# Hybrid RG-LRU and Hyena layer on eight cores: filter activations in two contiguous loads, decay factors made on the chip, four loads moved to later places

## The chip, the cores and the metric

One Trainium2 chip; the program runs on 8 cores, each with a matrix engine (TensorE, PE in the profile), VectorE (DVE), ScalarE (ACT), GpSimd (POOL) and SyncE (SP, which only issues transfers here), and its own 16 DMA engines. The metric is the device time of the slowest core in microseconds, as the median of several executions.

## The reference

One layer: an input projection, a group of gated linear recurrences (RG-LRU, both directions), a group of second-order long convolutions (Hyena), an output projection and a convolutional feed-forward network. The change touches the filter of the long convolution:

```python
def hyena_filter_fft(L, w1, b1, w2, b2, w3, freq):
    ...
    h = jnp.sin(fr[0] * (feats @ w1.astype(f32) + b1.astype(f32)))
    h = jnp.sin(fr[1] * (h @ w2.astype(f32) + b2.astype(f32)))
    h = (h @ w3.astype(f32)).reshape(L, HY_ORDER, 2, D_HY)
    ...
    h = h * jnp.exp(-t[:, None] * deltas[None, :])[:, None, None, :]
    ...
    return jnp.fft.rfft(circ, axis=0)
```

`h` before `w3` is the hidden activation of a small network over 2048 latent and 128 context positions (twice that many in the circular filter); the factor `exp(-t * deltas)` is the decay, one number for each position and channel.

## The kernel before

Three blocks follow each other: `in_proj` (projection, recurrences, hidden activations of the filter network), `hyena` (the long convolutions) and `tail`. Each block ends at a barrier of all five engines: no engine begins the next one before the last instruction of every engine's list in this one is through, and that of SP's list counts as through when its transfer is issued, not when it lands. In the trace the barrier after `in_proj` shows as line L360.

**The end of `in_proj`.** The hidden activations were stored to DRAM early (`hidden`, 64 x 4352 in two halves). Near the end the memory of the projection's inputs becomes free piece by piece and is reused under the name `early` for what `hyena` needs first. POOL clears the halves of `early["hidden"]` that must be zero (L982), then adds the recurrences' last states (L986, L991) and finishes the last unit (L998, L1002). SP issues in one list, in order: the decay factors of the first channel tile (L400, 128 x 4352), the weights w3 and a table (L401, L402), the hidden activations as four strided loads (L407, L408), then v, the tables and the context tables (L415), and last the stores of the recurrences' and the last units' results (L374, L471, L379, L389). DVE meanwhile scans the last recurrence (L739 to L773) and convolves the next to last unit (L714 to L731), whose result SP stores by L379.

**`hyena`.** It runs over 4 channel tiles with 2 orders each, 8 turns in all, after a beginning (`START`) that makes the first filter. The order of the steps in START and in a turn is written out by hand as a string, one token for a step: `t` taps (hidden activations times w3, DVE multiplies by the decay), `g` first half of the filter's Fourier transform, `h` its second half, `r f s b p k` the steps of the convolution, `C0` to `C4` the same for the context, `a A` the late modulation weights. Every engine walks the same string and takes its own part of each step. After `g` and after `f` the data is rearranged through DRAM: SP sends a batch (`_send`) and fetches it two batches later (`_fetch`), in order, from one list. `h0` needs all eight fetches of the filter, `s0` all eight of the convolution. In START, ACT also issues bulk loads at the tokens `L2` (two pieces of late weights, 0.5 MB each), `L1` (gates, 1.1 MB) and `L0` (the inverse table back1, 2 MB). In each turn M0 and M1 are places of bulk loads; M1 of an even turn loads the decay factors of the next channel tile (128 x 4352, 2.2 MB) and w3. POOL multiplies in `s` (L1606) and `k` (L1622).

Of the kernel before, what the change touches and what calls it, by code (L numbers as in the profile page):

```python
# [13 lines left out]
P = 128  # L14
# [49 lines left out]
FILLED = {"mlp": 3, "act_c": 5, "hyena": 9}  # L64
# [109 lines left out]
EARLY_LOADED = ["filter", "v", "first_table", "second_table", "ctx_rolled_table", "ctx_back_table", "back1_table", "gates"]  # L174
# [27 lines left out]
def in_proj(nc, sem, d, keep):  # L202


    with ExitStack() as ctx:
# [154 lines left out]
        with nc.Block() as block:  # L360
            @block.sync
            def _(sp):
# [34 lines left out]
                def load_filter_inputs():  # L397

                    loaded = early_loaded["filter"]
                    sp.dma_start(early["decay"], d["decay"][0]).then_inc(loaded, 16)  # L400
# [3 lines left out]
                    for way in range(2):  # L404
                        half = slice(way * HY_FH, way * HY_FH + HY_FH)
                        to, of = by_position(early["hidden"][half]), by_position(d["hidden"])
                        sp.dma_start(to[:, 0:32, half], of[:, 0:32, half]).then_inc(loaded, 16)  # L407
                        sp.dma_start(to[:, 32 + way], of[:, 32 + way]).then_inc(loaded, 16)  # L408

                def load_first_turn(names):  # L410

                    sp.wait_ge(result_stored, stored_before(N_IN - 2))
                    for name in names:
                        source = d["pre"][0] if name == "v" else d[name].rearrange("p g n -> p (g n)")
                        sp.dma_start(early[name], source).then_inc(early_loaded[name], 16)  # L415
# [60 lines left out]
            def _(act):  # L476
# [170 lines left out]
                for b in range(NB):  # L647
                    if b == 2:
                        act.wait_ge(hidden_stored, 32)
# [286 lines left out]
            def _(pool):  # L936
# [40 lines left out]
                pool.wait_ge(hidden_stored, 32)  # L977

                pool.wait_ge(x_gated, NB * CT)
                upper, lower = by_position(early["hidden"][HY_FH:]), by_position(early["hidden"][:HY_FH])  # L980
# [181 lines left out]
STEPS = {"r": "turn_rows", "f": "first", "s": "second", "b": "back1", "p": "turn_pairs", "k": "back2", "t": "taps", "g": "f_first",  # L1162
         "h": "f_second", "H": "f_second_late", "a": "ada", "A": "ada_turn"}
OTHERS = {"C0": "ctx_turn", "C1": "ctx_taps", "C2": "ctx_forward", "C3": "ctx_back", "C4": "ctx_filter", "M0": "bulk_middle",
          "M1": "bulk_last", "L0": "load_tables", "L1": "load_first_gates", "L2": "load_first_late"}


def in_order(text):
# [4 lines left out]
START = in_order("t0 t1 t2 g0 r0 t3 g1 g2 t4 g3 g4 t5 t6 g5 C1 t7 g6 r1 L2 g7 f0 L1 f1 f2 C4 f3 r2 h0 L0 f4 f5 h1 r3 "  # L1173
                 "f6 h2 h3 f7 h4 h5 h6 h7")
FIRST = in_order("C0 t0 g0 t1 C1 g1 C2 t2 t3 t4 M0 g2 g3 t5 a0 g4 A0 s0 t6 g5 s1 s2 s3 b0 t7 a1 s4 g6 b1 A1 s5 b2 s6 "
                 "g7 b3 s7 b4 b5 a2 A2 b6 b7 a3 M1 p0 p1 p2 p3 A3 k0 h0 p4 p5 k1 h1 p6 p7 C3 h2 h3 k2 C4 k3")
BOTH = in_order("r0 r1 f0 f1 f2 f3 t0 r2 C0 H4 t1 f4 f5 r3 H5 H6 f6 H7 f7 g0 C1 g1 t2 t3 C2 t4 g2 g3 M0 t5 g4 t6 a0 "
                 "s0 s1 A0 g5 t7 s2 s3 g6 b0 s4 a1 b1 s5 b2 s6 g7 b3 A1 s7 b4 b5 a2 b6 A2 b7 a3 p0 A3 p1 p2 p3 k0 p4 "
                 "C3 p5 h0 h1 k1 p6 M1 p7 h2 k2 C4 h3 k3")
# [15 lines left out]
def hyena(nc, sem, d, keep, finished):  # L1195


    with ExitStack() as ctx:
        def sb(name, shape, dt=F32):
# [12 lines left out]
        z = sb("hy_z", [P, T])  # L1212
        sent = sb("hy_sent", [P, 8, 4, P])
# [24 lines left out]
        filter_loaded, first_loaded, second_loaded, ctx_rolled_loaded, ctx_inv_loaded, back1_loaded, v_loaded, gates_loaded = (  # L1238
            early_loaded[q] for q in ("filter", "first_table", "second_table", "ctx_rolled_table", "ctx_back_table",
# [1253 lines left out]
```

## Time and profile before

| what | us |
|---|---|
| median of 3 runs (lowest to highest) | 1400.72 (1386.09 to 1404.84) |
| the profiled execution | 1403.6 |
| its span on the slowest core, 6 | 1401.8 |
| spans of the other cores | 1374.9 to 1394.8 |

The profile tells of core 6 unless another is named. Times in rows are from the start of its span. `in_proj` fills the span to 521, START runs from 533 to 588, the eight turns to some 1085, and `tail` to the end. A row of an engine ends with the idle time ahead of the instruction and what ended it; "PEq L360" is the matrix engine's own sequencer at the barrier.

### The profile page before, as it was taken

How to read it: one execution, taken by the hardware profiler on the slowest of the kernel's cores; microseconds unless marked ns; L12 is line 12 of the kernel's file. 1: busy time of each engine (PE TensorE's matmuls, PEld its weight loads, DVE VectorE, ACT ScalarE, POOL GpSimd, SP SyncE). 2: the span in 40 equal slices, each digit the busy share in tenths (PEclk: the TensorE clock that was granted, in tenths of full speed). 3: DMA queues.
4: the chain of work that ended last, by engine and by line, in shares of the span. 5: the costliest groups of instructions: out<-in, count | busy, mean ns of one | idle time of the engine just before them, and what ended most of it. 6: DMA issues, size and time to landing. Idle time of an engine off the chain costs nothing. (4 is left out here: it accounts for less than half of the span.)

```text
span 1401.8 us, 21063 instructions; the slowest of 8 cores (1374.9 to 1401.8 us)
## 1 busy us (share of the span) xinstructions
PE 1256.7 (90%) x7984; PEld 1066.8 (76%) x7984; DVE 898.9 (64%) x1460; ACT 712.2 (51%) x1272; POOL 405.9 (29%) x343
## 2 busy tenths in 40 slices
PE   5588999999999986599999998999878989999997
PEld 2376777777777674487869786878768879999996
DVE  5678469469469492445546644565443798999853
ACT  4563551542542742356757674666555445554541
POOL 4354323322332340031313212220214354232211
PEclk9689999999999997799999999999998899999999
DMA  8640021012011059865676857685743332444460
GB/s 262 182 155 31 16 72 69 15 61 73 22 57 63 21 128 266 251 205 182 197 220 194 227 170 222 185 238 152 231 135 98 144 105 88 142 147 151 155 206 33
DMA packets 125460, 195.17 MB, mean 139 GB/s; under 512 B 16622, under 2 KB 87662, under 8 KB 121710
## 3 DMA queue, kind: packets, MB, share of 16 engines
q1 hardware_dynamic: 116720, 158.63, 37.6%
q10 hardware_dynamic: 8640, 35.20, 8.0%
q8 instruction: 64, 1.05, 0.3%
q14 instruction: 36, 0.29, 0.1%
HBM read 146.63 MB, written 46.96 MB: 138 GB/s over the span
## 5 line engine op out<-in xcount | busy, mean ns | idle before, releaser
L1606 POOL TENSOR_TENSOR early<-early,home 128x512 f32<-128x512 f32 x64 | 85.3, 1337 | 312.6 <-ACT early L1554 312.4
L1875 PE MATMUL tail_banks<-tail_in_hi,tail_w_split 128*128 128x272 f32 (+1 forms) x656 | 148.8, 317 | 0.9 <-POOL tail_w_split L2055 0.9
L1055 PE MATMUL in_banks<-xh_rest,in_w_hi 128*128 128x512 f32 (+2 forms) x384 | 138.2, 360 | 0.0
L1055 PE MATMUL in_banks<-xl_rest,in_w_hi 128*128 128x512 f32 (+2 forms) x384 | 135.2, 352 | 0.0
L1055 PE MATMUL in_banks<-xh_rest,in_w_lo 128*128 128x512 f32 (+2 forms) x384 | 135.2, 352 | 0.0
L481 ACT ACTIVATE padded<-in_banks 128x384 f32<-128x384 f32 (+1 forms) x78 | 33.1, 468 | 164.0 <-PE in_banks L1055 74.4
L1875 PEld LDWEIGHTS tail_banks<-tail_in_hi,tail_w_split 128*128 128x128 f32 x656 | 112.6, 189 | 1.1 <-issue 1.0
L1875 PE MATMUL tail_banks<-tail_in_lo,tail_w_split 128*128 128x272 f32 (+1 forms) x328 | 103.9, 317 | 0.0
L1411 PE MATMUL conv_bank<-hy_spectrum,early 128*128 128x128 f32 x512 | 73.5, 296 | 23.1 <-DMA hy_spectrum<-swap_first_dram 21.2
L2146 DVE SCALAR_TENSOR_TENSOR ffn_hidden<-grid,tail_early,ffn_hidden 128x256 f32<-128x256 f32 x176 | 87.3, 496 | 10.5 <-ACT grid L2016 5.0
L1445 PEld LDWEIGHTS filter_bank<-early 128*128 128x128 f32 x512 | 64.8, 197 | 34.0 <-issue 26.8
L1673 DVE COPY home<-filter_bank 64x512 f32<-64x512 f32 x64 | 44.5, 695 | 66.9 <-ACT home L1566 41.2
L1411 PEld LDWEIGHTS conv_bank<-hy_spectrum,early 128*128 128x128 f32 x512 | 66.9, 207 | 26.6 <-issue 23.7
L1666 DVE TENSOR_TENSOR hy_by_channel<-filter_bank,early 128x512 f32<-128x512 f32 x64 | 44.0, 690 | 67.0 <-PE filter_bank L1445 62.0
L1457 PE MATMUL filter_bank<-f_spectrum,early 128*128 128x128 f32 x512 | 66.0, 279 | 20.9 <-issue 19.2
L1457 PEld LDWEIGHTS filter_bank<-f_spectrum,early 128*128 128x128 f32 x512 | 61.4, 194 | 26.0 <-issue 24.3
L1055 PE MATMUL in_banks<-xh_first,in_w_hi 128*128 128x512 f32 x160 | 71.2, 445 | 10.1 <-ACT y_own L489 5.5
L1445 PE MATMUL filter_bank<-early 128*128 128x128 f32 x512 | 69.1, 283 | 12.1 <-PEq L360 11.1
L1055 PEld LDWEIGHTS in_banks<-xl_rest,in_w_hi 128*128 128x128 f32 x384 | 72.3, 188 | 8.7
L1055 PEld LDWEIGHTS in_banks<-xh_rest,in_w_lo 128*128 128x128 f32 x384 | 72.2, 188 | 8.7
L1055 PEld LDWEIGHTS in_banks<-xh_rest,in_w_hi 128*128 128x128 f32 x384 | 72.2, 188 | 8.7
L140 POOL TENSOR_TENSOR in_w_hi<-in_w_whole,zero 128x1024 fp32r<-128x1024 f32 x20 | 46.3, 2316 | 110.4 <-PE in_banks L1055 83.1
(270 smaller groups left out, 3256.1 us busy)
## 6 DMA issues: line engine op xcount, KB each, us to landing
swap_f_first_dram<-hy_sent SPq DMA_DIRECT2D x64, 256.0 KB, 5.5
f_spectrum<-swap_f_first_dram SPq DMA_DIRECT2D x64, 256.0 KB, 4.8
swap_first_dram<-hy_sent SPq DMA_DIRECT2D x64, 256.0 KB, 3.8
hy_spectrum<-swap_first_dram SPq DMA_DIRECT2D x64, 256.0 KB, 4.9
tail_early<-w_up_in SPq DMA_DIRECT2D x29, 512.0 KB, 3.9
in_w_whole<-w_in_in SPq DMA_DIRECT2D x20, 512.0 KB, 3.6
home<-x_rows_in SPq DMA_DIRECT2D x17, 512.0 KB, 7.9
pre_dram<-in_result SPq DMA_DIRECT2D x8, 1088.0 KB, 5.4
```

What stands on the lines that cost most here:

```text
L140: nc.gpsimd.tensor_tensor(wb["hi"][:, u], wb["whole"][:], wb["zero"], ALU.add).then_inc(wb["hi_ready"], 1)
L481: last = nc.scalar.activation(padded[:, to:to + width], bank[:, first:first + width], ACT.Copy)
L1055: last = pe.matmul(by_tile(out, b), weight[:, u, k], in_block(first, rest, b, k), start=(k == 0 and j == 0), stop=(k == KM - 1 and j == 2))
L1411: last = pe.matmul(four(bank)[:, q], second_t[:, g], spectrum[:, g], start=True, stop=True)
L1445: last = pe.matmul(four(bank)[:, q], hidden[:, rt * P:rt * P + P], w3[:, f_order(order, turn)], start=True, stop=True)
L1457: last = pe.matmul(four(bank)[:, q], second_t[:, 4 * j + q], f_spectrum[:, 4 * j + q], start=True, stop=True)
L1606: nc.gpsimd.tensor_tensor(swapped[:, j % 2], swapped[:, j % 2], f_im[:, 4 * j:4 * j + 4], ALU.mult).then_inc(cross_ready, 1)
L1666: nc.vector.tensor_tensor(flat4(taps[:, j % 2]), filtered, flat4(decay[:, 4 * j:4 * j + 4]), ALU.mult).then_inc(out[stage], 1)
L1673: nc.vector.tensor_copy(to[64:128], filtered[64:128])
L1875: last = pe.matmul(out, weight[:, slot, i], value(k), start=(first and i == 0 and j == 0), stop=(final and i == tiles - 1 and j == 2))
L2146: last = nc.vector.scalar_tensor_tensor(out=lat, in0=grid[:, f % 2, dy:dy + OWN_LAT // GRID_W, dx:dx + GRID_W], scalar=tap_weight(f, dy, d ...
```

## The change

The hidden activations are stored with positions in another order (position m of row tile t at m x 34 + t), so that SP reads them back in two loads of 64 whole rows of 2176 numbers; the matrix engine then reads every 34th number as its weights. The decay factors are no longer loaded. POOL multiplies `times` (128 x 34) with `deltas` (128 x 128), both kept on the chip, in four parts (8, 8, 8 and 10 row tiles of 128), and ACT takes exp(-x) in place: once at the end of `in_proj` and again in turns 0, 2 and 4 (`E` on POOL after `s7`, `X` on ACT among the `k` steps). The late weights (token W0), back1 in two halves (L0, L1) and the gates of the first turn (G0) move behind `f7`, `h5`, `h7` and into the first turn behind `A0`. The semaphores follow.

```diff
@@ in_proj, SP
                     loaded = early_loaded["filter"]
-                    sp.dma_start(early["decay"], d["decay"][0]).then_inc(loaded, 16)
...
                     for way in range(2):
-                        half = slice(way * HY_FH, way * HY_FH + HY_FH)
-                        to, of = by_position(early["hidden"][half]), by_position(d["hidden"])
-                        sp.dma_start(to[:, 0:32, half], of[:, 0:32, half]).then_inc(loaded, 16)
-                        sp.dma_start(to[:, 32 + way], of[:, 32 + way]).then_inc(loaded, 16)
+                        at = slice(way * POS_HALF, way * POS_HALF + POS_HALF)
+                        sp.dma_start(early["hidden"][way * HY_FH:way * HY_FH + HY_FH, at], d["hidden"][:, at]).then_inc(loaded, 16)
...
+                for to, of in ((keep["times"], d["filter_times"]), (keep["deltas"], d["filter_deltas"][0])):
+                    sp.dma_start(to[:], of).then_inc(hidden_stored, 16)
@@ in_proj, ACT (ahead of last_unit)
+                for n, part in enumerate(DECAY_PARTS):
+                    act.wait_ge(filled, FILLED["hyena"] + n + 1)
+                    to = by_position(early["decay"])[:, part]
+                    nc.scalar.activation(to, to, ACT.Exp, scale=-1.0).then_inc(early_loaded["filter"], 4)
                 last_unit()
@@ in_proj, POOL
-                for n, part in enumerate((upper[:, :33, :HY_FH], upper[:, 32, HY_FH:], lower[:, :32, HY_FH:], lower[:, 33])):
+                for n, part in enumerate((early["hidden"][HY_FH:, :POS_HALF], early["hidden"][:HY_FH, POS_HALF:])):
                     nc.gpsimd.memset(part, 0.0).then_inc(filled, 1)
                     pool.wait_ge(filled, FILLED["act_c"] + n + 1)
+                for part in DECAY_PARTS:
+                    to = by_position(early["decay"])[:, part]
+                    nc.gpsimd.tensor_tensor(to, keep["times"][:, part].unsqueeze(2).broadcast_to(to.shape),
+                                            keep["deltas"][:].unsqueeze(1).broadcast_to(to.shape), ALU.mult).then_inc(filled, 1)
                 pool.wait_ge(scanned, 12 * CT)
@@ hyena
+DECAY_PARTS = [slice(8 * j, 8 * j + 8 + (j == 3) * (ROW_TILES - 32)) for j in range(4)]
...
-START = in_order("t0 t1 t2 g0 r0 t3 g1 g2 t4 g3 g4 t5 t6 g5 C1 t7 g6 r1 L2 g7 f0 L1 f1 f2 C4 f3 r2 h0 L0 f4 f5 h1 r3 "
-                 "f6 h2 h3 f7 h4 h5 h6 h7")
+START = in_order("t0 t1 t2 g0 r0 t3 g1 g2 t4 g3 g4 t5 t6 g5 C1 t7 g6 r1 g7 f0 f1 f2 C4 f3 r2 h0 f4 f5 h1 r3 f6 h2 h3 "
+                 "f7 W0 h4 h5 L0 h6 h7 L1")
...
-                engine.dma_start(decay[:], d["decay"][ct]).then_inc(decay_loaded, 16)
...
-                            last = pe.matmul(four(bank)[:, q], hidden[:, rt * P:rt * P + P],
+                            last = pe.matmul(four(bank)[:, q], hidden[:, rt:POS:ROW_TILES],
                                              w3[:, f_order(order, turn)], start=True, stop=True)
...
+                    elif stage == "decay":
+                        if order == 0 and ct + 1 < CT:
+                            act.wait_ge(exponents_ready, 4 * ct + j + 1)
+                            part = decay[:, DECAY_PARTS[j]]
+                            nc.scalar.activation(part, part, ACT.Exp, scale=-1.0).then_inc(decay_ready, 1)
...
+                    if stage == "exponents":
+                        if order == 0 and ct + 1 < CT:
+                            if j == 0:
+                                pool.wait_ge(deltas_loaded, 16 * ct + 16)
+                                pool.wait_ge(out["taps"], ct * 16 + 16)
+                                pool.wait_ge(out["ctx_taps"], ct * 2 + 2)
+                            part = decay[:, DECAY_PARTS[j]]
+                            nc.gpsimd.tensor_tensor(part, times[:, DECAY_PARTS[j]].unsqueeze(2).broadcast_to(part.shape),
+                                                    deltas[:].unsqueeze(1).broadcast_to(part.shape),
+                                                    ALU.mult).then_inc(exponents_ready, 1)
```

POOL's list at the end of `in_proj`, from the clearing of the hidden activations' halves on; before:

```order
L982 MEMSET early 64x33x64 [waits hidden_stored,rg_x_gated,in_beside_done,in_block_done]
L982 MEMSET early 64x64 [waits filled]
L982 MEMSET early 64x32x64 [waits filled]
L982 MEMSET early 64x128 [waits filled]
L986 TENSOR_TENSOR home<-home 128x384 [waits rg_scanned,filled]
L986 TENSOR_TENSOR home<-home 128x18
```

The same place of POOL's list now, with `times` and `deltas` as the operands of the new products:

```order
L984 MEMSET early 64x2176 [waits hidden_stored,rg_x_gated,in_beside_done,in_block_done]
L984 MEMSET early 64x2176 [waits filled]
L988 TENSOR_TENSOR early<-times,deltas 128x1024 [waits filled]
L988 TENSOR_TENSOR early<-times,deltas 128x1024 x2
L988 TENSOR_TENSOR early<-times,deltas 128x1280
L992 TENSOR_TENSOR home<-home 128x384 [waits rg_scanned]
L992 TENSOR_TENSOR home<-home 128x18
```

Two clearing instructions stand where four stood, and four products come in ahead of the wait for the scans.

SP's list of the filter's inputs at the end of `in_proj` (`mlp_w` is w3), of which the last two come a second time; before:

```order
L400 DMA early<-decay_in 128x4352 [waits in_beside_done,in_block_done]
L401 DMA early<-mlp_w_in 128x256
L402 DMA early<-filter_first_table_in 128x128
L407 DMA early<-hidden_dram 64x32x64 [waits filled]
L408 DMA early<-hidden_dram 64x128
```

The same place of SP's list now:

```order
L400 DMA early<-mlp_w_in 128x256 [waits in_beside_done,in_block_done]
L401 DMA early<-filter_first_table_in 128x128
L405 DMA early<-hidden_dram 64x2176 [waits filled]
L405 DMA early<-hidden_dram 64x2176
L412 DMA early<-pre_dram 128x2176 [waits in_result_stored]
```

The load of the decay is gone, and the hidden activations take two issues, not four.

ACT's list in START around the last filter batch (`hy_sent<-filter_bank` is `g7`, `hy_sent<-conv_bank` an `f`); before:

```order
L1310 DMA early<-w_ada_late_in 128x1024
L1310 DMA wada_late<-w_ada_late_in 128x1024
L1544 ACTIVATE hy_sent<-filter_bank 128x512 [waits f_first_mm]
L1538 ACTIVATE hy_sent<-conv_bank 128x512 [waits f_sent0_done,first_mm]
L1276 DMA early<-pre_dram 128x2176
L1538 ACTIVATE hy_sent<-conv_bank 128x512 [waits f_sent1_done,first_mm]
```

ACT's list now from the last `f` of START on (`home<-filter_bank` is an `h`):

```order
L1559 ACTIVATE hy_sent<-conv_bank 128x512 [waits f_sent7_done,first_mm]
L1328 DMA early<-w_ada_late_in 128x1024
L1328 DMA wada_late<-w_ada_late_in 128x1024
L1583 ACTIVATE home<-filter_bank 64x512 [waits f_second_mm]
L1584 ACTIVATE home<-filter_bank 64x512
```

The late weights are issued behind `f7` (and the inverse table's halves, L1323, behind `h5` and `h7`); the gates (`pre_dram`) are no longer issued in START.

## Rows read from the trace of the kernel before

**Rows 1.** PE's waits, 440 to 640 us: us in total, times, longest.

```profile
PE filter_bank L1457 <- issue: 19.2, 1, 19.2
PE filter_bank L1445 <- PEq L360: 11.1, 1, 11.1
```

**Rows 2.** Busy time by stretch: PE, PEld, DVE, ACT, POOL, clock, DMA share, GB/s.

```profile
555.00:574.00 19.00, 0.17 (x1) 0.20 (x2) 0.00 (x0) 2.75 (x9) 0.00 (x0) 0.55 0.82 251
```

**Rows 3.** SP's timeline: start, us of the issue, what.

```profile
509.89 10.99 SPq L408 DMA_DIRECT2D early<-hidden_dram  x1
...
530.77 1.42 SPq L389 DMA_DIRECT2D pre_own_dram<-home  x2
```

**Rows 4.** DVE's timeline at the end of in_proj.

```profile
506.47 2.42 DVE L739 SCALAR_TENSOR_TENSOR home<-home 128x2176 f32<-128x2176 f32 x1 [0.28 <-ACT home L571]
...
528.39 1.44 DVE L731 SCALAR_TENSOR_TENSOR in_result<-wrapped,params,in_result 128x8 f32<-128x8 f32 x4
```

**Rows 5.** PE's timeline: t0, h0 of START, s0 of turn 0.

```profile
532.63 4.73 PE L1445 MATMUL filter_bank<-early 128*128 128x128 f32 x24 [11.12 <-PEq L360]
...
573.83 2.05 PE L1457 MATMUL filter_bank<-f_spectrum,early 128*128 128x128 f32 x8 [19.20 <-issue]
...
602.08 1.14 PE L1411 MATMUL conv_bank<-hy_spectrum,early 128*128 128x128 f32 x8
```

**Rows 6.** ACT's timeline: the eviction of g7.

```profile
550.88 0.60 ACT L1544 ACTIVATE hy_sent<-filter_bank 128x512 f32<-128x512 f32 x1 [0.28 <-PE filter_bank L1449]
```

**Rows 7.** DMA issues of 547 to 575: count, KB, median us to landing.

```profile
f_spectrum<-swap_f_first_dram SPq DMA_DIRECT2D x8, 256.0 KB, 6.4
swap_f_first_dram<-hy_sent SPq DMA_DIRECT2D x5, 256.0 KB, 11.3
```

**Rows 8.** DMA issues of 612 to 621, in turn 0.

```profile
f_spectrum<-swap_f_first_dram SPq DMA_DIRECT2D x4, 256.0 KB, 4.5
swap_f_first_dram<-hy_sent SPq DMA_DIRECT2D x2, 256.0 KB, 2.3
```

**Rows 9.** POOL's timeline at the end of in_proj.

```profile
503.31 4.19 POOL L982 MEMSET early<- 64x2112 f32 x4 [6.38 <-PE in_norm_banks L1067]
...
526.27 3.10 POOL L1002 TENSOR_TENSOR home<-home 128x514 f32<-128x514 f32 x2
```

**Rows 10.** POOL's instructions by form, whole run: busy, mean ns.

```profile
L940 POOL TENSOR_TENSOR home<-home 128x2176 f32<-128x2176 f32 x4 | 19.6, 4892 | 75.0 <-ACT home L557 75.0
```

**Rows 11.** DVE's six scans (L773) in two stretches: us busy.

```profile
487.00:498.00 11.00, 9.67 (x6) 1.00 0.00 0
511.00:519.00 8.00, 5.86 (x6) 1.00 1.01 282
```

**Rows 12.** POOL's five products L945 in two stretches: us busy.

```profile
406.00:413.00 7.00, 5.43 (x5) 1.00 0.18 48
487.00:498.00 11.00, 9.42 (x5) 1.00 0.00 0
```

**Rows 13.** PE's timeline in turn 0: back1, then turn_pairs, which reads every 32nd number.

```profile
618.54 1.95 PE L1419 MATMUL conv_bank<-early,hy_spectrum 128*128 128x128 f32 x16
...
624.51 2.04 PE L1427 MATMUL conv_bank<-ident,hy_by_channel 128*128 128x128 f32 x16 [0.21 <-ACT hy_by_channel L1557]
```

**Rows 14.** The page's costliest groups: the taps, and s with its waits.

```profile
L1445 PE MATMUL filter_bank<-early 128*128 128x128 f32 x512 | 69.1, 283 | 12.1 <-PEq L360 11.1
...
L1411 PE MATMUL conv_bank<-hy_spectrum,early 128*128 128x128 f32 x512 | 73.5, 296 | 23.1 <-DMA hy_spectrum<-swap_first_dram 21.2
```

**Rows 15.** POOL's timeline: the first k of turn 0.

```profile
629.92 1.30 POOL L1622 TENSOR_TENSOR hy_z<-early 128x512 f32<-128x512 f32 x1 [8.55 <-DVE early L1654]
```

**Rows 16.** DMA issues of 577 to 588: count, KB, median us to landing.

```profile
early<-back_table_in ACTq DMA_DIRECT2D x1, 2048.0 KB, 11.5
...
hy_spectrum<-swap_first_dram SPq DMA_DIRECT2D x2, 256.0 KB, 10.2
```

**Rows 17.** ACT's timeline in turn 0: the first h, behind the p steps.

```profile
630.42 0.59 ACT L1562 ACTIVATE home<-filter_bank 64x512 f32<-64x512 f32 x1 [2.52 <-PE filter_bank L1457]
```

More of the change, by code:

```diff
@@ L62 @@
 LAT, CTX = 0, 1
[L64 removed]
+FILLED = {"mlp": 3, "act_c": 5, "hyena": 7}
 ADA_EARLY = 2 * D_MODEL
@@ L173 @@
 assert EARLY_AT["ctx_tmp"].stop <= EARLY_WORDS
-EARLY_LOADED = ["filter", "v", "first_table", "second_table", "ctx_rolled_table", "ctx_back_table", "back1_table", "gates"]
+EARLY_LOADED = ["filter", "v", "first_table", "second_table", "ctx_tables", "back1_table", "gates"]
 HALF_ROW = GRID_W // 2
@@ L1301, in load_for_tail, with loads @@
                     load_piece(engine, d, keep, keep["w_whole"], n)
-            def loads(engine, stage, ct, order, turn):
-                if stage == "load_tables":
-                    engine.dma_start(back1_t[:], d["back1_table"]).then_inc(back1_loaded, 16)
+            def loads(engine, stage, j, ct, order, turn):
+                if stage == "load_table":
+                    part = slice(16 * j, 16 * j + 16)
+                    engine.dma_start(back1_t[:, part], d["back1_table"][:, part]).then_inc((back1_loaded, back1_rest_loaded)[j], 16)
                 elif stage == "load_first_gates":
@@ L1318, in loads @@
                         load_v(engine, ct + 1)
+                        if ct + 2 < CT:
+                            load_deltas(engine, ct + 2)
                     else:
@@ L1414, in batch @@
                         pe.wait_ge(slots_ready, turn * 8 + j + 1)
-                        if turn == 0 and j == 0:
-                            pe.wait_ge(back1_loaded, 16)
+                        if turn == 0 and j % 4 == 0:
+                            pe.wait_ge((back1_loaded, back1_rest_loaded)[j // 4], 16)
                         for q in range(4):
@@ L1526, in batch @@
                     if stage.startswith("load_") or stage.startswith("bulk_"):
-                        loads(act, stage, ct, order, turn)
+                        loads(act, stage, j, ct, order, turn)
                     elif stage == "turn_rows":
@@ L2300, in context_tables, with context_rows @@
     return forward.transpose(1, 0, 2, 3), np.stack([back_re, back_im], 1)
+MASKED_TIME = 1000.0
+def context_rows(tile):
+    m = np.arange(P)
+    return 64 * tile + m % 64 + SEQ_CTX * (m // 64)
 def filter_tables():
@@ L2318, in filter_tables @@
         angle = omega[:, None] * bands[None, :]
-        feats[:, rt * P:rt * P + P] = np.concatenate([t[:, None], np.cos(angle), np.sin(angle)], 1).T
-        row = np.exp(-t[:, None] * deltas[None, :])
-        row[n == length] = 0.0
-        decay[:, :, rt, :] = row.reshape(P, CT, P).transpose(1, 0, 2)
-    return feats, decay
+        feats[:, m * ROW_TILES + rt] = np.concatenate([t[:, None], np.cos(angle), np.sin(angle)], 1).T
+        times[:, rt] = np.where(n == length, f32(MASKED_TIME), t)
+    return feats, times, np.tile(deltas.reshape(CT, 1, P), (1, P, 1))
 def build(nc, d):
@@ L2457, in layout @@
         "w_down": units(w_down[0]).reshape(KM, P, 2, HALF_KF, P).transpose(0, 2, 1, 3, 4),
-        "ident": np.eye(P, dtype=f32), "feats": feats, "decay": decay,
+        "ident": np.eye(P, dtype=f32), "feats": feats,
+        "filter_times": times, "filter_deltas": deltas,
         "filter_first_table": filter_first.astype(f32), "second_table": second.astype(f32), "back1_table": back1.astype(f32),
-        "ctx_forward_table": ctx_forward.astype(f32),
+        "ctx_forward_table": np.stack([ctx_forward.transpose(1, 0, 2, 3).reshape(2 * P, 2, P)[context_rows(tile)]
+                                       for tile in range(2)], 1).astype(f32),
     }
```

67 lines of the change are left out of this document (38 added, 29 removed).

## The prediction

> **What bounds the kernel now.** I read the cores first: all do the same work, and the slowest, core 6, sets the time; its span is 1401.8 us and its execution 1403.6. Then the matrix engine's waits: between 440 and 640 us it stands still twice for long, 11.1 us ahead of the first taps and 19.2 us ahead of the first `h` [rows 1]. Outside these two it is the engine that works almost all the time, and the change touches just this stretch, so the question is what ends each wait.
>
> The first wait ends at the barrier, not at a load. PE's own sequencer is named [rows 1, 5], and PE starts at 532.63. The last to arrive is SP, whose last issue ends at 530.77 + 1.42 = 532.2 [rows 3]. SP could not be earlier by much: it waits for DVE's last instruction, which ends at 528.39 + 1.44 = 529.8 [rows 4], and for POOL's, at 526.27 + 3.10 = 529.4 [rows 9]. So DVE's chain from 506.47 on, scans and then the convolution, sets the start of the taps. SP's 10.99 us at the hidden activations [rows 3] lie ahead of that and cost nothing by themselves.
>
> The second wait ends with a transfer that stood in a queue. ACT has evicted the last filter batch at 550.88 + 0.60 = 551.5 [rows 6]; h0 starts at 573.83 [rows 5], 22.3 us later, while the DMA engines are busy 0.82 of the time and PE does nothing [rows 2]. A send took 11.3 us to land and a fetch 6.4 [rows 7]; in turn 0, with no bulk load beside them, 2.3 and 4.5 [rows 8]. The backlog is the decay, the tables, the late weights and the gates.
>
> **The change part by part.**
>
> *Backlog gone.* The decay (2.2 MB) is not loaded, late weights and gates (2.1 MB) and back1 (2 MB) come after f7. What is left (hidden activations, v, second table, some 4.5 MB) is issued from 507 on and has the time to the barrier to land. Then g7 to h0 is one issue, a send, an issue, a fetch: 0.4 + 2.3 + 4.5 = 7.2 us [rows 8] instead of 22.3, or -15.1. The other bound has the latencies of turn 0 with a bulk load beside them, 10.2 us for a fetch [rows 16]: 12.9, or -9.4. I take -15.1, as no bulk load is left beside this chain. Next late is PE's own work: r2 ends some 3 us after g7, so about 4 us of waiting stay. That is long enough to leave the clock at its lower level when h0 starts, as now [rows 2], so I book nothing for the clock.
>
> *POOL's four products ahead of the scans.* They cover 4352 numbers a partition; a product of 2176 takes 4.89 us alone [rows 10], so 9.8 us. They can start when the clearing ends, at 503.31 + 4.19 = 507.5 [rows 9] (two clearings of the same total size replace four), which is in the middle of DVE's chain [rows 4]. There the two engines get in each other's way: six scans take 9.67 us in a stretch where POOL multiplies, 5.86 where it does not [rows 11], and POOL's five products 9.42 against 5.43 [rows 12]. So 5.43 us of POOL's work delayed DVE by 3.8, or 0.70 us for each. Here POOL's next product is always ready, and before the long scan DVE has five short or middling instructions between which one can slip, so up to 1.0. I take 0.85: 9.8 x 0.85 = +8.3, bounds 6.9 and 9.8. Behind DVE wait SP's last stores, POOL's sum of the states (the same wait for the scans), and by the barrier everyone. SP gives back a little, since its issues no longer stand in a full queue: -0.3. The barrier moves by +8.0.
>
> *ACT's four exponentials* come after the last eviction of the next to last unit, by estimate 1.2 us each (twice the 0.60 of 512 columns [rows 6]), 5 in all. Each follows its product, so the last ends soon after the last product, by estimate 1 to 2 us later than ACT is free for the last unit now. The last unit's three taps and POOL's sums follow, but POOL is held by the scans anyway until some 526, so this costs nothing; without that cover it would be +2 at the barrier.
>
> *START after h0.* W0 and back1 (3 MB) are now issued just when the sends and fetches of `f` finish. s0 comes 28.3 us after h0 [rows 5]; PE's work between the two does not change. The fetches that s0 needs should land with some us to spare, so 0. If that cover fails, see the second rival. The gates have 30 us until the first `k`.
>
> *Every 34th number as weights.* Nothing in the trace has this stride. The nearest row is turn_pairs, which reads every 32nd: 16 matmuls take 2.04 us against 1.95 for 16 with contiguous weights [rows 13], 6 ns each. With 512 matmuls of the taps [rows 14]: +3.1, if each lies on PE's path. The lower bound is 0.
>
> *The turns.* In turns 0, 2 and 4 POOL's products follow `s7` and take 9.8 us; POOL is idle there for 8.55 us before the first `k` [rows 15], and the second `k` comes late enough for the rest, so 0. If the first product gets ahead of DVE's last `s` sum, it holds back a `b` by 2.4 us: 3 turns, up to +7. ACT's exponentials of 1.1 us fit into its gaps, such as 2.52 us ahead of the first `h` [rows 17]. The decay's loads leave the turns; PE's waits there, 21.2 us in all in the s steps [rows 14], are mostly in turns in which gates and v are loaded, not the decay: 0, lower bound -3. The two small loads early in `in_proj` stand in SP's list ahead of a wait for rows: 0.
>
> Sum for the profiled execution: -15.1 + 8.0 + 3.1 = -4.0, so 1399.6. The median of the runs is 2.9 below that execution (1400.7 against 1403.6), so the forecast is **1397 us**, no change that could be told: about 2% is what a measurement of this kernel can tell from none.
>
> **The rivals.**
>
> *POOL's products do not hold DVE.* If the lock of [rows 11, 12] is only one of large operands in the same tile, or if DVE's instructions win, the barrier stays, and -15.1 + 3.1 = -12.0 leaves 1389. For it: SP would then even be earlier. Against it: both engines lost in that stretch, and by nearly all of the other's work (5.86 + 5.43 = 11.3 us of work took 9.8).
>
> *The backlog moves into the end of START.* This one ends slower. Place: the fetches of `f` behind W0, L0 and L1. Price: 2 MB of bulk took 11.5 us, and a fetch beside it 10.2 [rows 16]; 3 MB in its place make some 17 us, starting when f7 is evicted, 12 us after h0. It decides when the last fetch lands more than 28.3 us after h0: 12 + 17 = 29, and in the worst order, a send and a fetch both behind it, 35, so s0 up to 7 us late: 1397 + 7 = 1404. Against it: ACT's and SP's transfers interleave, and the bulk now starts after the sends 0 to 6 are out.
>
> *Weights with a stride load slowly.* The Trainium skill, SBUF — State Buffer, in the note on cachelines under "Door 1: The DMA port swizzle", says that an access which leaves a 16-byte line pays a penalty, and here each number lies in another line. As a mechanism of this kernel: if reading takes as long as a second load, each of the 512 matmuls of the taps, which take some 0.12 us each (1.95 / 16 [rows 13]), comes 0.12 later, which is +62 in place of 3.1 and gives 1456; from 0.06 on it is over 2%. The row of turn_pairs, whose numbers lie as far apart, shows 0.006; by that row the rule costs little here.
>
> **How the numbers follow.** Forecast, 1391 to 1402: 0.45. Products that do not hold DVE, 1383 to 1391: 0.25. Backlog moved, or the `b` steps held in three turns, 1402 to 1411: 0.22. Slow weights, 1425 or more: 0.04. The rest, 0.04, is split between faster by over 2% (below 1373) and some other loss. The runs of the kernel before lie 19 us apart, so the cases blur at their ends. The range 1384 to 1408 leaves out the slow weights and the ends of the neighbours. By 2%: faster 0.02, no change 0.93, slower 0.05.
>
> **What would show it.** In the profile of the changed kernel: the four products at about 508 with DVE's L739, L746 and small steps stretched between them, scans ending near 526 instead of 518; the taps starting near 541 instead of 532.6; sends and fetches in START of 2 to 5 us; the wait ahead of h0 about 4 us and h0 near 567; s0 of turn 0 near 595 with no wait; taps at 6 ns more each. The prediction is wrong if the taps start before 536 or after 545, if h0 waits over 10 us, if s0 of turn 0 waits for a fetch, or if the turns, from s0 of turn 0 to the last, are over 8 us longer or shorter than before.

## The result and the profile after

The changed kernel is slower: the ratio of its time to that of the kernel before is 1.048, with a 95% interval of 1.036 to 1.060; its profiled execution took 1452.75 us, its span 1451.0 on core 7, the slowest. The forecast was 1397. Ratios in this text compare executions in the faster of the program's two states; the changed kernel's took 1452.75, 1467.12 and 1467.63 us, so the profiled one is the fastest of them.

The table compares stage lengths, each from a core's first matmul of one stage to that of the next ("turn 0" is from its s0 to s0 of turn 1). Each number is the median of the eight cores, so that one core's luck does not count; "end" is the median span. The last three columns are experiments told further down.

| stage (us) | before | after | tiles in order | tables first | tables first, ACT's decay |
|---|---|---|---|---|---|
| last input matmul to t0 | 10.4 | 17.7 | 17.7 | 17.7 | 10.5 |
| t0 to h0 | 38.8 | 32.9 | 26.1 | 32.4 | 33.4 |
| h0 to s0 of turn 0 | 28.4 | 34.9 | 35.9 | 28.5 | 28.7 |
| turn 0 | 62.5 | 72.6 | 65.4 | 63.5 | 63.4 |
| turn 1 | 61.1 | 68.6 | 61.1 | 61.0 | 61.1 |
| turn 2 | 61.8 | 70.6 | 63.1 | 63.1 | 63.2 |
| turns 3 to 6, mean | 62.0 | 67.0 | 61.7 | 61.8 | 61.7 |
| turn 7 to the tail | 36.0 | 40.8 | 36.8 | 37.2 | 37.1 |
| tail | 311.4 | 317.3 | 311.9 | 312.1 | 312.0 |
| end | 1379.3 | 1445.4 | 1386.5 | 1384.7 | 1375.8 |

First come the matrix engine's waits in the changed kernel, as in [rows 1]: us in total, times, longest.

```profile
PE filter_bank L1466 <- PEq L360: 17.7, 1, 17.7
...
PE filter_bank L1478 <- issue: 4.9, 1, 4.9
PE conv_bank L1440 <- DVE hy_spectrum L1679: 4.1, 3, 1.6
...
PE conv_bank L1432 <- DMA hy_spectrum<-swap_first_dram: 1.9, 1, 1.9
```

The wait ahead of h0 fell from 19.2 to 4.9, that ahead of t0 grew from 11.1 to 17.7, and the waits of s for its fetches nearly went (21.2 to 1.9, [rows 14]). The engine waits less than before and still ends later, so the loss must be in its work. The page of the profile shows where among its costliest groups (busy us, mean ns of one, then idle time). These are the weight loads of the taps in the kernel before, and then their weight loads and their matmuls in the changed one.

```profile
L1445 PEld LDWEIGHTS filter_bank<-early 128*128 128x128 f32 x512 | 64.8, 197 | 34.0 <-issue 26.8 <-DVE hy_by_channel L1666 7.1 <-DVE home L1674 0.2
```

```profile
L1466 PEld LDWEIGHTS filter_bank<-early 128*128 128x128 f32 x512 | 130.3, 339 | 36.8 <-issue 27.9
...
L1466 PE MATMUL filter_bank<-early 128*128 128x128 f32 x512 | 132.4, 407 | 17.7 <-PEq L360 17.7
```

The same 512 matmuls were 69.1 us in [rows 14]: 63.3 us more, 0.124 each. A weight load takes 339 ns instead of 197. The engine's timeline of the changed kernel says the same (start, length): the 24 taps at the start of START took 4.73 us in [rows 5].

```profile
537.50 6.09 PE L1466 MATMUL filter_bank<-early 128*128 128x128 f32 x24 [17.69 <-PEq L360]
...
544.74 2.10 PE L1466 MATMUL filter_bank<-early 128*128 128x128 f32 x8
...
571.02 2.04 PE L1478 MATMUL filter_bank<-f_spectrum,early 128*128 128x128 f32 x8 [4.86 <-issue]
...
606.00 1.14 PE L1432 MATMUL conv_bank<-hy_spectrum,early 128*128 128x128 f32 x8
```

The group at 544.74, eight taps in 2.10 us, took 1.06 before. The transposes of pairs read every 32nd number as weights, and their weight loads stay at the 199 ns of the kernel before:

```profile
L1448 PEld LDWEIGHTS conv_bank<-ident,hy_by_channel 128*128 128x128 f32 x256 | 33.7, 199 | 3.8 <-ACT hy_by_channel L1578 3.8
```

At the end of the first block DVE's timeline is to be read against [rows 4]. Three of the instructions that matter took this long in the kernel before:

```profile
508.93 2.42 DVE L746 TENSOR_TENSOR home<-home 128x2176 f32<-128x2176 f32 x1
511.27 0.16 DVE L751 TENSOR_TENSOR injected<-home,params 128x8 f32<-128x8 f32 x1
...
511.69 0.23 DVE L758 SCALAR_TENSOR_TENSOR home<-injected,params,home 128x8 f32<-128x8 f32 x1
```

In the changed kernel the same steps, and then POOL's four products that stand beside them, are these:

```profile
504.72 2.43 DVE L742 SCALAR_TENSOR_TENSOR home<-home 128x2176 f32<-128x2176 f32 x1 [0.25 <-ACT home L570]
507.19 4.00 DVE L749 TENSOR_TENSOR home<-home 128x2176 f32<-128x2176 f32 x1
511.11 1.86 DVE L754 TENSOR_TENSOR injected<-home,params 128x8 f32<-128x8 f32 x1
513.07 1.84 DVE L758 TENSOR_TENSOR home<-home,params 128x8 f32<-128x8 f32 x2
514.83 2.31 DVE L761 SCALAR_TENSOR_TENSOR home<-injected,params,home 128x8 f32<-128x8 f32 x1
```

```profile
505.57 11.52 POOL L988 TENSOR_TENSOR early<-times,deltas 128x1024 f32<-128x1024 f32 x4
```

Beside the four products four DVE instructions take 1.6 to 2.1 us longer each than before; those on eight numbers take 1.8 to 2.3 us instead of about 0.2. That is 7 us, and the barrier moved by 7.3.

The sends and fetches of START now land as quickly as in a turn of the kernel before [rows 8]; in [rows 7] they took 11.3 and 6.4 us. These are the DMA issues from 538 to 572 (count, KB, median us):

```profile
swap_f_first_dram<-hy_sent SPq DMA_DIRECT2D x8, 256.0 KB, 2.0
f_spectrum<-swap_f_first_dram SPq DMA_DIRECT2D x8, 256.0 KB, 4.0
```

The last turn and the tail contain no taps, and yet on cores 2, 3, 6 and 7 they are together 12 to 17 us longer than before. These are core 7's last turn and tail in the kernel before (columns as in [rows 2]):

```profile
1027.00:1067.00 40.00, 33.59 (x271) 32.05 (x267) 15.64 (x30) 19.35 (x36) 12.39 (x14) 0.84 0.28 94
1067.00:1379.00 312.00, 294.78 (x1900) 287.16 (x1900) 250.38 (x407) 144.09 (x293) 94.39 (x127) 0.97 0.41 131
```

And these are its stretches in the changed kernel, where the tail starts at 1130:

```profile
1090.00:1130.00 40.00, 35.72 (x254) 34.78 (x254) 13.57 (x30) 18.54 (x34) 13.51 (x14) 0.70 0.25 72
1130.00:1440.00 310.00, 305.69 (x1898) 297.93 (x1898) 243.08 (x398) 143.97 (x291) 95.20 (x124) 0.92 0.40 128
```

The granted clock was 0.70 and 0.92 of full speed, a mixture of its levels 1.2 and 2.4 GHz, while the engine was busy for 35.7 of 40 and 305.7 of 310 us.

### The profile page after: what moved, and what is told of

Its sections match the earlier page's. It is cut to its first block and busy times, and to the rows that moved or that the text cites. A ratio compares the mean times of both kernels' runs of the same rounds, so it can differ in the third digit from the quotient of the medians.

```text
span 1451.0 us, 21101 instructions; the slowest of 8 cores (1429.0 to 1451.0 us)
## 1 busy us (share of the span) xinstructions
PE 1335.5 (92%) x7984; PEld 1150.9 (79%) x7984; DVE 912.1 (63%) x1460; ACT 731.6 (50%) x1290; POOL 441.1 (30%) x357
## 5 line engine op out<-in xcount | busy, mean ns | idle before, releaser
L1466 PEld LDWEIGHTS filter_bank<-early 128*128 128x128 f32 x512 | 130.3, 339 | 36.8 <-issue 27.9
L1911 PE MATMUL tail_banks<-tail_in_hi,tail_w_split 128*128 128x272 f32 (+1 forms) x656 | 152.6, 323 | 0.4 <-POOL tail_w_split L2091 0.4
L1466 PE MATMUL filter_bank<-early 128*128 128x128 f32 x512 | 132.4, 407 | 17.7 <-PEq L360 17.7
L1911 PEld LDWEIGHTS tail_banks<-tail_in_hi,tail_w_split 128*128 128x128 f32 x656 | 116.5, 196 | 0.7 <-issue 0.6
L1565 ACT ACTIVATE hy_sent<-filter_bank 128x512 f32<-128x512 f32 x64 | 38.0, 597 | 103.9 <-PE filter_bank L1470 103.4
L1679 DVE TENSOR_TENSOR hy_spectrum<-hy_spectrum,early 128x512 f32<-128x512 f32 x64 | 61.6, 962 | 33.5 <-POOL early L1642 32.9
L1440 PEld LDWEIGHTS conv_bank<-early,hy_spectrum 128*128 128x128 f32 x512 | 63.8, 195 | 13.8 <-issue 13.2
L698 DVE COPY padded<-padded 128x2 f32<-128x2 f32 x27 | 15.1, 568 | 94.9 <-ACT padded L480 94.6
```

The lines of the kernel that those rows point to most:

```text
L1440: last = pe.matmul(four(bank)[:, q], spectrum[:, g], back1_t[:, g], start=True, stop=True)
L1466: last = pe.matmul(four(bank)[:, q], hidden[:, rt:POS:ROW_TILES], w3[:, f_order(order, turn)], start=True, stop=True)
L1565: nc.scalar.activation(sent[:, j].rearrange("p q c -> p (q c)"), filtered, ACT.Copy).then_inc(out[stage], 1)
L1679: nc.vector.tensor_tensor(spectrum[:, 4 * j:4 * j + 4], spectrum[:, 4 * j:4 * j + 4], swapped[:, j % 2], ALU.add).then_inc(slots_ready, 1)
L1911: last = pe.matmul(out, weight[:, slot, i], value(k), start=(first and i == 0 and j == 0), stop=(final and i == tiles - 1 and j == 2))
```

## The experiments

Two explanations are set against each other. Theory W: the taps' weights take nearly twice as long to load because of their stride. Rival D: the new work of POOL and ACT, or their traffic, slows the matrix engine.

### Tiles in order: the stride undone

```diff
-        feats[:, m * ROW_TILES + rt] = np.concatenate([t[:, None], np.cos(angle), np.sin(angle)], 1).T
+        feats[:, rt * P + m] = np.concatenate([t[:, None], np.cos(angle), np.sin(angle)], 1).T
...
-                        sp.dma_start(early["hidden"][way * HY_FH:way * HY_FH + HY_FH, at], d["hidden"][:, at]).then_inc(loaded, 16)
+                        sp.dma_start(to[:, :, half], of[:, :, half]).then_inc(loaded, 16)
...
-                             last = pe.matmul(four(bank)[:, q], hidden[:, rt:POS:ROW_TILES],
+                             last = pe.matmul(four(bank)[:, q], hidden[:, rt * P:rt * P + P],
```

> The changed kernel with one part undone: the hidden activations stand in the order of row tiles again, so the taps read 128 neighbouring numbers as weights, and the two loads fetch them in pieces of 64 numbers; two clearings, POOL's products, ACT's exponentials and the moved loads stay. Theory W (the weights' stride costs): a taps' weight load falls from 339 ns to some 195, the taps' busy time from 132 to 69 us, each turn is 7.5 to 8 us shorter, and the span goes from 1451 to about 1388 (512 x 0.123 us = 63 less), 8 to 12 us below the kernel before. Rival D (the new work on POOL and ACT in the turns, or their traffic in the same memory, slows the matrix engine's loads): the taps stay above 300 ns and the span above 1440. The start of the taps stays at 535 to 538 by both.

The ratio to the kernel before is 1.004 (0.998 to 1.010), and the slowest core's span is 1397.3 instead of 1451.0. The taps' weight loads (min, median, max in ns) are quick again:

```profile
L1468 PEld LDWEIGHTS filter_bank<-early x512: 186/192/334, 537.9 to 987.3; 128*128 128x128 f32 x171
```

W holds and D falls, since POOL's and ACT's new work is all still there. START and turns 0 to 6 are 49 us shorter than in the changed kernel, not 63: some 14 us of the slow loads had only filled time in which the engine would have waited, as the next run shows from the other side. The expected gain over the kernel before did not come: h0 to s0 of turn 0 is 7.5 us longer than there, and turns 0, 2 and 4 are 2.9, 1.3 and 1.2 us longer. Both were on the prediction's list at zero. These are two waits of the slowest core, 6, and then the transfers behind the first of them (issues from 572 to 593; count, KB, median us):

```profile
PE conv_bank L1434 <- DMA hy_spectrum<-swap_first_dram: 16.0, 4, 9.8
...
PE conv_bank L1442 <- DVE hy_spectrum L1681: 4.9, 4, 1.6
```

```profile
early<-back_table_in ACTq DMA_DIRECT2D x2, 1024.0 KB, 13.9
...
hy_spectrum<-swap_first_dram SPq DMA_DIRECT2D x4, 256.0 KB, 13.6
```

The last fetches that s0 needs take 13.6 us (median) beside the late weights and the inverse table.

### The kernel before with the stride alone

```diff
-                             last = pe.matmul(four(bank)[:, q], hidden[:, rt * P:rt * P + P],
+                             last = pe.matmul(four(bank)[:, q], hidden[:, rt:POS:ROW_TILES],
```

> The kernel before with nothing changed but the weights of the taps, which are every 34th number of the hidden activations (so the taps multiply other positions than they should; the decay, loads, order and engines' lists are as before). Theory W: taps at about 339 ns a weight load, 63 us more in all, so about 1460 us against 1396, ratio 1.045. Rival D: no change, within 1%.

The ratio is 1.023 (1.016 to 1.031), half of what I expected. The weight loads are as slow as in the changed kernel, and the wait of s for its fetches, 21.2 us on the slowest core in [rows 14], is almost gone on the slowest core of this run:

```profile
L1445 PEld LDWEIGHTS filter_bank<-early x512: 316/341/345, 527.5 to 1025.2; 128*128 128x128 f32 x171
```

```profile
PE conv_bank L1411 <- DMA hy_spectrum<-swap_first_dram: 1.6, 1, 1.6
```

So W holds again: the stride alone costs 48 us in the median core (1427.3 against 1379.3), about the 49 above. The slower taps give the transfers time, so a part of the 63 us only replaces waits. It replaces most on the cores that waited most, and these had set the time before: core 6, the slowest there, loses 25 us.

### Which strides, and which operations

```diff
+                        tap_stride = 34 if turn is None else (32, 33, 16, 8, 4, 2, 1)[turn]
...
+                             last = pe.matmul(four(bank)[:, q], hidden[:, rt:rt + (P - 1) * tap_stride + 1:tap_stride],
...
+                            pair_stride = (32, 31, 30, 28, 24, 16, 8, 2)[turn]
```

> The changed kernel with another stride of the taps' weights in each turn, so that they read other positions than they should: 34 in START, then 32, 33, 16, 8, 4, 2, 1 in turns 0 to 6. The transposes of pairs of turn 0 to 7 read every 32nd, 31st, 30th, 28th, 24th, 16th, 8th and 2nd number. Looked at: the mean duration of a weight load and the distance between them, by stride. Theory W1 (any stride beyond a 16 byte line costs): 339 ns for strides 4 and more, about 190 to 200 for 1, something between for 2. Theory W2 (multiples of 32 numbers or powers of two are quick, as the transposes of before at 32): 32, 16, 8 near 195 and 33 and 34 at 339, and transposes at 31, 30 and 28 at 339 too. Theory W3 (a transpose loads its weights in another way than a matmul): all strides of the taps from 2 or 4 on slow, the transposes quick at every stride.

The taps' weight loads of START and turns 0 to 6, strides 34, 32, 33, 16, 8, 4, 2, 1 in that order (min, median, max in ns):

```profile
L1468 PEld LDWEIGHTS filter_bank<-early x64: 317/342/344, 536.4 to 558.6; 128*128 128x128 f32 x64
L1468 PEld LDWEIGHTS filter_bank<-early x64: 293/312/332, 584.4 to 614.3; 128*128 128x128 f32 x64
L1468 PEld LDWEIGHTS filter_bank<-early x64: 303/326/330, 655.6 to 689.2; 128*128 128x128 f32 x64
L1468 PEld LDWEIGHTS filter_bank<-early x64: 291/311/313, 735.0 to 765.3; 128*128 128x128 f32 x64
L1468 PEld LDWEIGHTS filter_bank<-early x64: 312/335/338, 804.6 to 835.7; 128*128 128x128 f32 x64
L1468 PEld LDWEIGHTS filter_bank<-early x64: 308/329/332, 874.6 to 905.5; 128*128 128x128 f32 x64
L1468 PEld LDWEIGHTS filter_bank<-early x64: 192/197/201, 944.6 to 968.7; 128*128 128x128 f32 x64
L1468 PEld LDWEIGHTS filter_bank<-early x64: 186/192/192, 1006.4 to 1030.1; 128*128 128x128 f32 x64
```

The step lies between stride 2 (197 ns) and stride 4 (329 ns), and there is nothing special about 32 or powers of two: all strides from 4 on take 311 to 342 ns. The transposes of pairs at strides 31, 28 and 2 (turns 1, 3 and 7):

```profile
L1449 PEld LDWEIGHTS conv_bank<-ident,hy_by_channel x32: 197/200/284, 709.9 to 721.1; 128*128 128x128 f32 x32
...
L1449 PEld LDWEIGHTS conv_bank<-ident,hy_by_channel x32: 193/206/258, 853.4 to 863.1; 128*128 128x128 f32 x32
...
L1449 PEld LDWEIGHTS conv_bank<-ident,hy_by_channel x32: 196/207/262, 1109.5 to 1116.8; 128*128 128x128 f32 x32
```

The transposes are quick at every stride, as W3 says, and W2 falls.

The Trainium skill, Advanced Engine Details and Errata, "SBUF Cachelines", says that a line has 16 bytes and that two accesses must fall into one to hide the memory's latency. At stride 2 two 4-byte numbers share 16 bytes and at stride 4 one stands alone: the taps agree (197 against 329 ns), the transposes do not (200 ns at stride 31 on this core, up to 216 on others). The same holds of the note that the prediction cited, in the Trainium skill, SBUF — State Buffer, under "Door 1: The DMA port swizzle": it was borne out for matmuls and not for transposes.

### The pairs by an ordinary matmul

```diff
-                            last = pe.transpose(four(bank)[:, q], flat[:, g:4096:32], ident[:])
+                            last = pe.matmul(four(bank)[:, q], flat[:, g:4096:32], ident[:], start=True, stop=True)
```

> The kernel before with one operation changed: the transposes of pairs (every 32nd number as weights, the identity moving) are ordinary matmuls with the identity. The result is the same product in two passes instead of one, so 512 weight loads instead of 256. Theory W3 (a transpose loads strided weights without the penalty, a matmul does not): a weight load takes some 311 ns, as the taps' at a stride of 32, and a pitch of some 0.22 us. Rival (what was special is the tile or the place of these numbers, not the operation): some 200 ns, as the transposes.

```profile
L1427 PEld LDWEIGHTS conv_bank<-ident,hy_by_channel 128*128 128x128 f32 x512 | 115.3, 312 | 3.8 <-ACT hy_by_channel L1557 3.8
```

The load takes 312 ns in the same tile, place and stride where the transpose takes 199, so it is the operation that matters. An ordinary matmul also needs two passes here, 512 loads instead of 256, and what in the operation makes the difference is not shown. The profiled execution took 1495 us.

### The first decay by ACT

```diff
                 last_unit()
+                for rt in range(ROW_TILES):
+                    last = nc.scalar.activation(early["decay"][:, rt * P:rt * P + P], keep["deltas"][:], ACT.Exp,
+                                                scale=keep["times"][:, rt:rt + 1])
...
-                for part in DECAY_PARTS:
-                    to = by_position(early["decay"])[:, part]
-                    nc.gpsimd.tensor_tensor(to, keep["times"][:, part].unsqueeze(2).broadcast_to(to.shape),
-                                            keep["deltas"][:].unsqueeze(1).broadcast_to(to.shape), ALU.mult).then_inc(filled, 1)
```

> As the kernel with tiles in order, and the first decay factors are made by ACT alone, 34 instructions exp(scale x deltas) of 128 numbers after its last unit; POOL's four products at the end of the first block are left out, those in the turns stay. Theory L (POOL's products slow DVE's chain, which moves the barrier): DVE's chain is short again, the scans end 5 to 6 us earlier, and the taps start at 529 to 533 instead of 535 to 538; the run is 5 to 7 us faster than with tiles in order. Rival M (the barrier waits for something else that came with the change, such as ACT's last unit or SP's list): taps still start at 535 or later. If ACT's 34 instructions take over 0.35 us each, they end after the barrier and would take part of the gain back.

DVE's chain is as in the kernel before again (its second instruction takes 2.42 us, not 4.00), but t0 came 14.6 us after the last input matmul, not 10.4. On core 0 ACT's exponentials end at 527.7, and t0 is at 528.0.

```profile
517.64 10.04 ACT L673 ACTIVATE early<-deltas,times 128x128 f32<-128x128 f32 x34
```

L holds for DVE, but ACT became the new last arrival and took over half of the gain. The 5 to 7 us that were expected did not come: the median core's span is 1389.2 against 1386.5 with tiles in order, and the profiled execution took 1401.6 us. Cores 6 and 7 are long in turns 0 and 1. On core 7 turn 1 takes 73.4 us instead of 61, with the matrix engine busy and its clock low (columns as in [rows 2]):

```profile
665.00:737.00 72.00, 71.71 (x486) 60.84 (x484) 34.32 (x63) 42.04 (x78) 11.69 (x12) 0.78 0.50 157
```

### The tables at the start of START

Both runs have tiles in order and `START = in_order("L0 L1 W0 t0 t1 t2 ...")`. The second also leaves the first decay to ACT, with 12 exponentials ahead of the last unit's gates and 22 behind it.

> The kernel with tiles in order (contiguous weights), but the inverse table's two halves and the late weights are issued at the very start of START, ahead of t0, instead of behind f7, h5 and h7. Theory B (these loads stood ahead of the fetches that s0 of turn 0 needs; h0 to s0 was 35.9 us in the median core, 28.4 in the kernel before): h0 to s0 falls back to 28 to 30, no wait of s0 in turn 0; 3 MB at some 250 GB/s take 12 us and are through before most sends, so t0 to h0 grows by 0 to 4 from 26.1. Net 4 to 7 us faster than with tiles in order. Rival (the loads only move the wait to h0, since sends and fetches of the filter then stand behind them): t0 to h0 grows by 7 or more and the total stays.

The ratio is 1.002 (0.998 to 1.006). As B says, s0 lost its wait (28.5 us from h0, as before), but h0 comes 6.3 us later; its wait is 11.9 us on core 6. So the rival is right about the sum: the median core gained 1.8 us over tiles in order, not the expected 4 to 7.

> As the kernel with the tables first, and the first decay factors are made by ACT alone, 12 of its 34 exponentials in its idle time ahead of the last unit's gates and 22 behind its last unit; POOL's four products at the end of the first block are left out. With 34 behind the last unit the barrier came 14.6 us after the last input matmul, since ACT's 10 us ended 4 us after SP's last store; before 10.4, with POOL's products 17.7. Theory L (POOL's products beside DVE's chain were the 7.3 us): barrier back to 10 to 11.5, and with the tables first the median core is 10 to 14 us shorter than with tiles in order, some 1373 to 1378, and the run about 1380 to 1390, 0.5 to 1.5% below the kernel before. Rival: the barrier stays above 13.

```diff
+                    act.wait_ge(filled, FILLED["hyena"])
+                    first_decay(0, 12)
                     act.wait_ge(wb["block_done"], blocks_before(N_IN))
...
                 last_unit()
+                first_decay(12, ROW_TILES).then_inc(early_loaded["filter"], 16)
```

The barrier is back at 10.5 us. The median core is 8.9 us shorter than with the tables first and POOL's products, and 10.7 us shorter than with tiles in order. The ratio to the kernel before is 0.994 (0.992 to 0.997), a gain of 0.6%: clear of the noise, but small. The slowest core waits 10.9 us ahead of h0 behind the tables:

```profile
PE filter_bank L1481 <- issue: 10.9, 1, 10.9
PE filter_bank L1469 <- PEq L360: 10.5, 1, 10.5
```

### The tables spread further

This run changes the last kernel: L0 alone stands ahead of t0, W0 behind `f7`, L1 behind `A0` and G0 behind `b3` of turn 0.

> As the kernel with the tables first and the decay made by ACT (median core: t0 to h0 33.4 us, h0 to s0 28.7), but only the first half of the inverse table is issued ahead of t0; the late weights follow f7, the second half of the table comes behind A0 of the first turn and its gates behind b3. Theory B (what is issued ahead of a send or fetch in the 12 us before it delays it by its own size over some 250 GB/s): with 1 MB instead of 3 at the start, t0 to h0 falls to 26 to 29, and 1 MB behind f7 leaves h0 to s0 at 28 to 31; 3 to 6 us faster in the median core. Rival (the bytes only move on and hold the filter's sends of the first turn, so the first turn grows by as much): s0 to s0 of the first turn rises from 63.4 to 67 or more and the sum stays.

The ratio is 0.995 (0.992 to 0.998), no better. As B says, t0 to h0 fell to 27.4 and h0 to s0 stayed at 28.6; as the rival says, turn 0 grew from 63.4 to 70.7. On the slowest core an `h` now waits for its fetches:

```profile
PE filter_bank L1481 <- DMA f_spectrum<-swap_f_first_dram: 6.2, 1, 6.2
```

There are 3 MB of late weights and inverse table to load between the barrier and the middle of turn 0, and each of the three arrangements that were tried costs 6 to 8 us.

### POOL's products in the turns

This run changes the kernel with tiles in order: the tokens `E` stand behind the `p` steps and among the first `k`, and the first product waits for the last `b` step.

> The kernel with tiles in order, but in turns 0, 2 and 4 POOL's products for the next decay wait until the last back1 step of the turn is through, two stand ahead of the first k and one each behind the first and second. In the kernel with tiles in order the matrix engine waited 4.9 us in five b steps behind DVE's sums, 0.7 before, and turns 0, 2 and 4 were 2.9, 1.3 and 1.2 us longer than before. Theory H (a product that starts ahead of DVE's last sums of s holds them back by up to 1.6 us): these waits fall to about 1 us, and the three turns are 1 to 2 us shorter. Rival (the products cost the turns by slowing DVE wherever they stand, or k comes late): waits move to other lines, and the turns stay.

```diff
+                                pool.wait_ge(out["back1"], turn * 8 + 8)
```

The wait of b behind DVE's sums fell from 4.9 to 0.7 us, but the transposes that read k's products wait instead, as the line below shows for the slowest core. Turns 0, 2 and 4 are 66.4, 63.9 and 62.3 us against 65.4, 63.1 and 63.3 with tiles in order: turn 4 is shorter, but the three together are not. The ratio is 1.006 (1.003 to 1.010). H was right about the hold and wrong about its worth.

```profile
PE conv_bank L1415 <- POOL hy_z L1661: 4.2, 3, 2.1
```

This run changes the kernel with the tables first and ACT's decay: ACT makes the decays of the turns too, and POOL's products are gone.

> As the kernel with the tables first and the decay made by ACT, and in turns 0, 2 and 4 ACT makes the next decay alone too (34 exponentials in four groups among the k steps, 0.295 us each, so 6 us more of ACT in such a turn than its four long ones); POOL's products are gone altogether. Theory H (POOL's products hold DVE's last sums of s, so five b steps wait 4.9 us): these waits fall to below 1 us, and turns 0, 2 and 4 fall to 62 to 62.5 us from 63.4, 63.2 and 63.1. Rival (ACT's groups of 2.4 us hold its evictions of h and k, and the waits appear there): the turns stay at 63 or grow.

```diff
+                            for rt in range(DECAY_PARTS[j].start, DECAY_PARTS[j].stop):
+                                last = nc.scalar.activation(decay[:, rt], deltas[:], ACT.Exp, scale=times[:, rt:rt + 1])
```

The ratio is 1.007 (1.002 to 1.011), and turns 0, 2 and 4 take 67.6, 68.0 and 68.3 us instead of some 63, so the rival is right. ACT's groups hold back its own evictions, here those of the rows that f reads, for which the matrix engine waited 7.0 us in all on the slowest core of the run that this one changes:

```profile
PE conv_bank L1423 <- ACT early L1556: 19.0, 9, 5.1
```

## Why the prediction was wrong, point by point

- **Every 34th number as weights: the step that failed.** It booked 6 ns for each of 512 matmuls, +3.1 us, from the row of the pairs [rows 13]. Measured were 124 ns each, 63 us of work, of which 48 to 49 lengthened the run of the median core. The row that I took was nearest in stride, but it was a transpose, and a transpose does not pay what an ordinary matmul pays. The sign that the prediction named for such a loss came: from s0 of turn 0 to the last the changed kernel is some 46 us longer.
- **The rest of the distance.** Between the changed kernel and tiles in order lie 59 us (1445.4 against 1386.5). Beside the 49 in START and turns 0 to 6, 9 lie in the last turn and the tail, which have no taps, at a lower clock on four of the cores. No run shows that these are the stride's: the kernel before with the stride alone has 37.2 and 311.4 us there, and the run with ACT's first decay, which has no stride, lost as much in one turn at a clock of 0.78. In the changed kernel cores 2, 3, 6 and 7 lost this time, in that run cores 6 and 7. What set the clock stays open.
- **The third rival.** It had the mechanism, and I gave it 0.04 because of that row. That its time, 1456, lies so near is partly luck: of its +62 only 48 to 49 showed, and the low clock and the two steps that were booked at zero made up for the difference. Its bound for a loss of 2% should also have been 0.07 us for each matmul, not 0.06.
- **Backlog gone.** Forecast -15.1, bounds -15.1 and -9.4; measured -12.7 (38.8 to 26.1 with tiles in order). The wait that stays, 4.9, was put at 4. Right.
- **POOL's products ahead of the scans.** Forecast +8.0, bounds 6.9 and 9.8; measured +7.3, and 7.2 of it gone when ACT took them over in two parts. Right, and the rival of 1389 falls. The scans ended at 523.2, some 3 us sooner than forecast: DVE's chain started 1.75 us sooner on this core, and it was held for 7.0 us instead of 8.3.
- **ACT's four exponentials.** Forecast 0. They took 4.12 us, and no row shows a cost.
- **START after h0.** Forecast 0, measured +7.5 with tiles in order: the second rival's mechanism, in its size (0 to 7). In the changed kernel it is hidden: 48 of the slow taps stand ahead of s0 and take 6 of the 6.5 us by which this stage grew.
- **The turns.** Forecast 0, up to +7; measured +5.4 in turns 0, 2 and 4 with tiles in order. The hold of b that was named is there, 4.9 us, but turns 0, 2 and 4 did not get shorter together without it, and 1.9 us in turn 0 went with the tables, not with POOL's products. What the rest is remains open.

Without the stride, the forecast would have been 7 us below the kernel before and the measurement is 6 above (1.004 x 1396 = 1402, interval 1394 to 1411): two costs that were booked at zero came at once, each near its bound, and gave the backlog's gain back. So the change traded a wait for h0 against one of the barrier and one of s0, and paid 48 to 49 us of the median core, 3.5%, for its weights.

## What to carry to other kernels

Lay out what a matrix engine reads as weights by neighbouring numbers; a transfer in small pieces off the path was far cheaper here than 512 loads with a stride. When a price is taken from a row, the operation must be the same, not only the shape and the stride. A bulk load that is moved delays what is sent behind it at the new place: price that queue too, and look there for what the old place had cost.

## What was not expected of the hardware

- The weight load of an f32 matmul, 128 x 128: 192 ns at stride 1, 197 at 2, 311 to 342 at 4 to 34. That of a transpose: 188 to 216 at strides 2 to 32, over all cores.
- A DVE instruction on eight numbers took 1.86 us while POOL multiplied 128 x 1024, 0.16 without.
- Slower matmuls took away waits of 20 us for transfers on the slowest core: a kernel with 63 us more work was only 2.3% slower.
